# Expert gathers asked for later: from the 16th pair on, each waits until the pair two places ahead has landed

## The edit

GpSimd gets one more wait in its loop over the pairs. `gathered` waits on the semaphore that all pieces of a gather raise when they land.

```diff
@@ -59,6 +59,7 @@
 LATE = PAIRS - 4
+NEAR = PAIRS // 2
 CUT = 14
@@ -487,6 +488,8 @@
                     buffer_free(gate_spot[1])
                     load_gate(1, 0, KT, "gate_in1")
                 buffer_free(spot(pair))
+                if pair >= NEAR:
+                    gathered(pool, pair - 2)
                 b, k = divmod(pair, TOPK)
                 if k == 0:
                     pool.wait_ge(S("eidx_ready"), b + 1)
```

## The computation

```python
    def blk(args):
        xt, et, gt = args
        us = jnp.take(u, et, axis=0)
        a = jax.nn.gelu(jnp.einsum('td,tkd->tk', xt, us), approximate=False) * gt
        vs = jnp.take(v, et, axis=0)
        return jnp.einsum('tk,tkd->td', a, vs)
...
        x = x + gate2[:, None, :] * _peer(h2, peer_wq[l], peer_keys1[l], peer_keys2[l], peer_u[l], peer_v[l])
    return _rmsnorm(x, final_norm_g)
```

## Where the time went without the edit

| | before |
|---|---|
| median of 3 runs | 968.36 us (967.94 to 969.92) |
| the profiled execution, its own time | 973.49 us |
| its span on the slowest core | 971.8 us |
| spans of the 8 cores | 964.4 to 971.8 us |
| granted TensorE clock of the cores | 0.745 to 0.796 |
| busy: TensorE, VectorE, ScalarE, GpSimd | 67%, 29%, 11%, 6% |
| DMA over the span | 322.78 MB, 332 GB/s |
| chain that ended last: DMA, TensorE, VectorE | 70%, 25%, 4% |

### Its profile

The page is one execution under the profiler, slowest core; times in us unless marked ns, Lnnn a source line. Parts: engine busy times, 40 slices in busy tenths (PEclk is TensorE's granted clock), DMA queues, the critical chain, the costliest instruction groups (busy, mean ns, idle before and its releaser), DMA issues.

```text
span 971.8 us, 7573 instructions; the slowest of 8 cores (964.4 to 971.8 us)
## 1 busy us (share of the span) xinstructions
PE 655.3 (67%) x3204; PEld 258.0 (27%) x3204; DVE 284.5 (29%) x393; ACT 108.5 (11%) x195; POOL 59.8 (6%) x63
## 2 busy tenths in 40 slices
PE   1575579989998797798889898856566334222235
PEld 0030123324443333233333353411233100000013
DVE  1002032344344315431441120000213553434432
ACT  1010110001110010010022231200212100000001
POOL 2000000000000000000000000000001212222210
PEclk9686687878788899999889885775778665556567
DMA  9999999999999999999999999999999999999995
GB/s 290 340 329 324 339 337 337 337 335 334 338 334 325 343 339 340 340 336 335 345 339 339 341 339 343 337 339 343 341 342 342 331 337 340 336 339 337 335 337 177
DMA packets 22876, 322.78 MB, mean 332 GB/s; under 512 B 2549, under 2 KB 2678, under 8 KB 3002
## 3 DMA queue, kind: packets, MB, share of 16 engines
q1 hardware_dynamic: 17002, 242.61, 73.9%
q0 software_dynamic: 5840, 79.69, 24.1%
HBM read 322.03 MB, written 0.26 MB: 332 GB/s over the span
## 4 chain that ended last, share of the span: by engine, by line
DMA 70%; PE 25%; DVE 4%; issue 1%; ACT 0%; SPq 0%; POOL 0%; DVEq 0%; POOLq 0%
DMA ring<-stream_dram 52%; DMA ring<-uv_dram,eidx 17%; PE ps L754 11%; PE ps L768 5%; PE ps L1130 2%; DVE ring L1507 1%; PE ps L816 1%; DVE acc L1182 1%; PE ps L959 1%; PE ps L784 1%; PE ps L906 1%; PE ps L1061 1%; PE ps L960 0%; PE ps L918 0%; PE ps L852 0%
## 5 line engine op out<-in xcount | busy, mean ns | idle before, releaser
L754 PE MATMUL ps<-ring,hT 128*128 128x512 f32 x576 | 301.7, 683 | 55.2 <-DMA ring<-stream_dram 53.0
L754 PEld LDWEIGHTS ps<-ring,hT 128*128 128x128 f32 x576 | 121.3, 217 | 237.8 <-issue 157.7
L1182 DVE SCALAR_TENSOR_TENSOR acc<-ring,cs,acc 128x2048 f32<-128x2048 f32 x45 | 105.8, 2351 | 131.0 <-DMA ring<-stream_dram 128.1
L1130 PE MATMUL ps<-ring,fa 128*32 128x512 f32 x208 | 47.0, 1036 | 98.1 <-DVE fa L1498 98.1
L1507 DVE CUSTOM_DVE_ANT_0 ring<-ring,h2rep 128x2048 f32<-128x2048 f32 x26 | 59.5, 2292 | 93.7 <-DMA ring<-uv_dram,eidx 93.6
L816 PE MATMUL ps<-ring,csb 128*32 128x512 f32 x256 | 48.6, 898 | 49.3 <-DMA ring<-stream_dram 49.3
L768 PE MATMUL ps<-ring,hT 128*32 128x512 f32 x448 | 66.1, 684 | 9.7 <-DMA ring<-stream_dram 9.7
L493 POOL DMA_INDIRECT ring<-uv_dram,eidx x26 | 40.9, 1572 | 102.3 <-PE ps L1130 80.1
L1130 PEld LDWEIGHTS ps<-ring,fa 128*32 128x32 f32 x208 | 7.9, 160 | 133.6 <-DVE fa L1498 115.3
L768 PE MATMUL ps<-ring,yT 128*32 128x512 f32 x128 | 27.2, 996 | 21.0 <-DMA ring<-stream_dram 21.0
L784 PEld LDWEIGHTS ps<-consts,ps_sb 128*128 128x128 f32 x224 | 32.6, 221 | 24.2 <-issue 24.1
(11 more groups left out here) (274 smaller groups left out, 399.7 us busy)
## 6 DMA issues: line engine op xcount, KB each, us to landing
ring<-stream_dram SPq DMA_DIRECT2D x114, 2048.0 KB, 25.3
ring<-stream_dram POOLq DMA_DIRECT2D x3, 2048.0 KB, 24.1
ring<-w_gate_dram POOLq DMA_DIRECT2D x3, 1024.0 KB, 29.6
hT<-xT_dram SPq DMA_DIRECT2D x1, 2048.0 KB, 10.2
ring<-w_gate_dram POOLq DMA_DIRECT2D x1, 2048.0 KB, 26.1
keys<-keys_dram SPq DMA_DIRECT2D x1, 1024.0 KB
ring<-w_gate_dram POOLq DMA_DIRECT2D x1, 768.0 KB, 32.3
ring<-uv_dram,eidx POOLq DMA_INDIRECT x26, 26.1
```

The lines of the kernel that those rows point to most:

```text
L754: mm = pe.matmul(ps[t][:, :], hT[:, 4 * j + k, P * t:P * t + P], ring[:, c % RING, k, :], start=(j == 0 and k == 0), stop=(j == 3 and k == 3))
L1130: mm = pe.matmul(ps[2][OWN * g:OWN * g + OWN, :], fa[:, (pair // GROUP) % 2, pair % GROUP, :], rows_of(pair, 1)[:, W * g:W * g + W], start ...
L1182: ins = dve.scalar_tensor_tensor(d, w, cs[:, k:k + 1], d, ALU.mult, ALU.add)
```

## Expected

The prediction took the kernel as bound by its DMA engines; the added wait summed to 0 if 3.0 us suffice for the transfer's start, plus 1 us for unevenness, giving 969.5 us, 8 times in 10 between 967 and 977.

## Measured

Slower: a run takes 1.1% more time than it did.

The changed kernel takes 980.36 us (median of 9 runs, 978.22 to 985.32); the kernel before, timed beside it, 970.37 us. The ratio is 1.0107, 95% interval 1.0085 to 1.0129: slower by some 10 us. The forecast was 969.5 us with 977 as its upper bound.

The account below looks back on a forecast made before the run.

Parts of the forecast that it names:

- The stretch is bound by DMA: Middle of the pairs: the DMA engines set the pace, share 1.00 at 338 GB/s, one 2 MB pair per 6.13 us.
- An ask falls into VectorE's dot: Each waiting ask: the landing also starts the dot, so the ask is done after 2.29 + 0.82 = 3.1 us.
- The 3.0 us that remain: After each waiting ask: 3.0 us of the 6.1 us interval are left to start the transfer; if enough, cost 0.
- 1 us in all pays for the engines' unevenness: Whole kernel: 1 us added to the sum for the DMA engines' unevenness at a shallow queue.
- The strongest way to slower: Some 12 pairs without gate load: start-up 4.1 us, 1.1 us late a pair, 13 us later; a tenth to half likelier.
- The tail stays as it is: Behind the last gather: gate pieces asked right behind the last pair, two pairs still in flight, so the tail is unchanged.

## Afterwards

### Why the prediction was wrong

The measured outcome is a kernel slower by 1.07% (about 10 us). (A gather of 2 MB is a pair; GpSimd's instruction that asks for it is the ask; it lands when its semaphore is full; the dot is VectorE's instruction on the landed pair. Pairs are counted from 0, and the waits stand on pairs 16 to 31.) **Its main cause is that two gathers in flight are too few for the 16 DMA engines, which are not in step: when a landing is told, most of the gather behind it has been moved too.** With the wait set to three places ahead instead of two, all else equal, the time was back to 1.0014 of the kernel before (0.9993 to 1.0035), and the rate from 860 to 930 us to 338 GB/s from 321. When pair 14 landed, 1.33 MB of the 2.1 MB of pair 15 had already been moved (mean of the eight cores), so 2.3 us of work were left, and the ask for the next pair was done only 3.1 us later.

Point by point:

- *The stretch is bound by DMA.* Right. In the changed kernel VectorE and GpSimd still wait for landings; what fell is the rate, from 340 to 286 GB/s (830 to 850 us) and from 339 to 321 (860 to 930 us), in the mean of the cores.
- *An ask falls into VectorE's dot and takes until 0.82 us behind it, done 3.1 us after the landing.* Right: 0.73 us until it starts and 2.37 us for itself. The Trainium skill says in "SBUF — State Buffer", section "Who interferes with whom", that VectorE and GpSimd share a port pair that acts as an exclusive lock, and that a VectorE instruction with two inputs in SBUF contends with a GpSimd instruction that reads SBUF. This case's traces agree in the times: the dot has two inputs in SBUF, and the ask takes 2.37 us beside a dot of 2,048 elements, 0.94 us beside one of 64; no run shows the ports. The cost was taken for nil, though, and is not: with the dots cut to 64 elements in both kernels the loss fell from 10.4 to 4.7 us.
- *The 3.0 us that remain suffice for the transfer's start, and 1 us in all pays for the engines' unevenness.* **This is the step that failed.** It took a pair in flight for 6.1 us of work on each engine. When pair 14 was told as landed, the share of busy DMA engines was already down to 0.67, and to 0.33 in the next 2 us (core 2), with pair 15 formally whole in the queue: two thirds of it had been moved already, in the mean of the cores. So 2.3 us of work were left instead of 6.1, against 3.1 us until the ask was done and, where one pair at a time was in flight, another 1.0 us until bytes moved. Unevenness was a term of 1 us in the sum; a kernel in which only pair 16 waits lost about 4 us (ratio 1.0045, 1.0013 to 1.0078), and with all the waits 10.
- *The strongest way to slower: a start-up of 4.1 us, worth 1.1 us a pair.* The size was near (a loss of 13 us named, 10 measured) by luck, the mechanism wrong. With the wait set to one place ahead, so that one pair is in flight, a gather took 7.4 us from the end of the ask to its landing, 1.2 us over an interval, not 4.1. In the changed kernel the pairs from 860 to 930 us stood 0.36 us further apart by the rates, not 1.1; the rest was lost at the first wait and behind the last dot. The Trainium skill ("DMA: Bandwidth & Descriptors", section "Anatomy of one DMA — SWDGE (gpsimd) path") puts the fixed cost of one transfer at about 2.0 us, most of it the receipt at the end; that run agrees with the size and not with the division: 1.0 us in the mean from the end of the ask to the first bytes (0.4 to 1.9), and 0.8 us from the last bytes to the start of the waiting dot.
- *The tail stays as it is.* Wrong by 2.6 us: from the last dot to the end 21.5 us instead of 18.9. But the late ask of the gate parts (the loads of gate weights behind the last gather) isn't the cause, as freeing the last four pairs from the wait brought those asks forward and left 21.5 us. Before, the data ended about 9 us behind the last dot, after about 12, which is what the 4.2 MB of gate parts need almost in full: when the last gather was told, 1.44 MB of them had been moved before and 0.51 MB after, and that lead is missing.

What stays open: which engines lag, and why. The rows show only their sum. The Trainium skill ("DMA: Bandwidth & Descriptors", section "Latency and other measured facts") says that two of the 16, 7 and 15, are usually slower; no run here shows engines one by one. Open too is why the share stands at 0.98 from 860 to 930 us while the rate is 5% down: the lead there is small (0.35 MB), idle engines make up 1.1 of the 3.8 us lost in that stretch, and for the rest the engines are busy for longer with the same bytes. That a third pair in flight removes this part too is shown; how it does so is not. And the runs don't settle how the 10 us divide between the last four waits and the twelve before them: freeing the last four gave 1.0070 (1.0049 to 1.0091).

### What to carry to other kernels

A DMA semaphore tells when the slowest of 16 engines is through, and the others may be most of a transfer ahead by then. Here a wait for a landing needed one transfer more behind it than the arithmetic of bytes and rate asked for (three in flight, not two), and with three the time could not be told from that of the deeper queue (1.0014, 0.9993 to 1.0035). Before adding such a wait, look at what the same landing sets off on VectorE: here every waiting ask by GpSimd then started inside that instruction. And where DMA is the bound, read the GB/s beside the share; a share of 0.98 stood beside a rate 9% down.

### What the runs showed of the hardware

- The lead of the engines inside one queue that never ran empty is two thirds of a 2 MB gather in the mean of the 16: 1.3 to 1.4 MB of the next gather had been moved when one was told, of which some 0.3 MB fall into the 0.8 us between a gather's last bytes and the start of the dot. With one of two pairs still untold the share of busy engines fell to 0.33. The pair that was then left landed 4.87 us behind the one before it instead of some 6.2, and the next one 7.85 us behind that.
- The lead builds up slowly. A single wait in the middle of the pairs cut it to 0.50 MB (dots 16 to 26) and left the rate afterwards at 336 GB/s; 110 us later it stood at 0.79 MB instead of 1.44, and the stretch behind the last dot was 20.6 us instead of 18.9.
- With one gather in flight it took 1.0 us in the mean from the end of an ask to the first bytes, 5.9 us for 2 MB, and 0.8 us from the last bytes to the start of the dot that waits for them.
- GpSimd starts an ask 0.73 us behind the landing it waits for, where VectorE's dot starts with it; a free ask takes 0.94 us.
